# Four quarters of x, K's and V's weights in step, and u's chunks ahead of pv's, in an 8-core hybrid decoder block

## The chip, the cores and the metric

The kernel runs on all 8 cores of one Trainium2 chip. The metric is device microseconds of the slowest core.

## What is computed

A decoder block over 1024 positions of width 1024. From the normed input `h` one projection gives u and v of a gated mixer, q, k and v of a windowed attention, and two gates. The two mixers are merged under the gates, added to x, and a convolution-gated feed-forward block follows.

```python
h = rmsnorm(x, g_mix[l])
proj = jnp.einsum('bsd,de->bse', h, w_in[l])
pu, pv, q, k, v, gate_a, gate_b = jnp.split(proj, splits, axis=-1)
y_a = spatial_gating(jax.nn.gelu(pu), jax.nn.gelu(pv), g_sgu[l], w_s[l], b_s[l])
y_b = swa_sink_attention(q, k, v, sinks[l], rel_bias)      # shapes left out
merged = sigmoid(gate_a) * (y_a @ w_pa) + sigmoid(gate_b) * (y_b @ w_pb)
x = x + merged @ w_out[l]
...
return rmsnorm(x, g_final)
```

`spatial_gating` norms gelu(pv) per position, multiplies it by a lower-triangular 128x128 matrix per group (with a bias), and multiplies the result by gelu(pu).

## The kernel before

Each core computes 128 positions of its own. It holds `EXT` = 258 columns of x: the 128 positions before, 2 positions of halo and its own 128. x lies transposed in `xt`: 8 blocks (`KD`) of 128 features, 258 columns each. All weights (some 60 MB) are read by every core.

**Weights.** They come as units of 128x1024 numbers (4 KB a partition), two units to a chunk of 1 MB, into a ring of 8 buffers (`raw`). `load(c)` (L385) starts chunk c on SyncE's queue; from chunk 8 on it first waits until the units that lay in its buffer are multiplied (`s_unit` counts finished units) or, for units that are split into two parts, until `s_lo` says so. Chunk 0 holds K's and V's weights, 1 and 2 those of q, 3 and 4 those of pv, 5 and 6 those of u (`pu`), from 7 on those of the gates.

**Order of the loads (L395 to L415).** First half of x, two small tables, K's weights, second half of x, V's weights, chunks 1 and 2; then SyncE waits for the bias rows that VectorE makes (`s_rrow`), stores them, and issues chunks 3, 4, 5, the matrix `wsT` of the spatial gating, chunk 6, the loads of the attention's bias band, chunk 7, and the rest. ScalarE's queue loads three small tensors (`bs_row`, `gs_row`, `par`).

**Projections.** `tile` (L910) multiplies one unit by 8 blocks of h. A matmul in float32 shows as two records in the timeline and as one in the order. `pair_job` (L919) does two units (64 columns of blocks, 16 matmuls of 128x130) into one of 4 PSUM slots. Jobs take the slots in turn by their place in `JOBS`: `open_slot(job)` (L902) makes TensorE wait until the job four places earlier is read out (`read_out`, L884). So g1 waits for the copy of g0's result by VectorE, `gate_out(0)`.

**pv** is the exception (L968 to L981): its weights and h are split into a high and a low part of fewer bits. ScalarE makes `w_hi` of each unit (`hi`, L453), VectorE `w_lo` (`lo`, L609), and TensorE does 48 products of 512 columns, 12 for each of 4 units; unit i waits for `s_lo`.

**The order on TensorE** is written out by hand in L929 to L1075: `WARMUP` products of ones, the bias rows of the gated mixer, `WARMUP2` more products of ones, K, the attention's bias rows, V, the sums of x's squares (L953 to L956, which wait for `ssq1`), q0, q1, the transposes of v, pv, `scores`, u0, u1, g0, the four spatial products, halo scores and g1, halo scores and g2, and so on.

**VectorE** (L631 on) makes h (L639, one instruction a block), folds the squares that ScalarE made (L642), stores the bias rows (L644), makes `h_lo`, then 1/rms of the row (L653 to L627), scales k, v and q (`q_out`), makes `w_lo` in two pairs. After pv it waits for ScalarE's gelu and squares (L496, L499), scales `gv` (L706), scales u0 and u1 (`scaled`), masks the band (L731, L733), does the softmax of the first half of the heads (L676 to L685), then `gate_out(0)`, `y_a(0)`, `y_a(1)`, the second softmax.

**ScalarE** after pv: gelu of pv and its squares for two halves, gelu of u0 and u1, then the exponentials.

## Time and profile before

| | us |
|---|---|
| median of 2 runs | 231.62 (231.24 to 231.99) |
| the profiled execution | 231.24 |
| its span, slowest core (core 3) | 229.5 |
| spans of the 8 cores | 227.9 to 229.5 |
| TensorE busy | 221.1 (96%) |
| VectorE busy | 116.3 (51%) |
| ScalarE busy | 82.9 (36%) |
| read from HBM | 61.81 MB, 272 GB/s |

The span runs from the first to the last instruction of a core; the profiled execution's own time is 1.74 us longer than its span. Times in the timeline count from the start of the span. A row's number in square brackets is how long its engine was idle before it, and what released it.

### The profile page before, as it was taken

How to read it: one execution, taken by the hardware profiler on the slowest of the kernel's cores; microseconds unless marked ns; L12 is line 12 of the kernel's file. 1: busy time of each engine (PE TensorE's matmuls, PEld its weight loads, DVE VectorE, ACT ScalarE, POOL GpSimd, SP SyncE). 2: the span in 40 equal slices, each digit the busy share in tenths (PEclk: the TensorE clock that was granted, in tenths of full speed). 3: DMA queues.
4: the chain of work that ended last, by engine and by line, in shares of the span. 5: the costliest groups of instructions: out<-in, count | busy, mean ns of one | idle time of the engine just before them, and what ended most of it. 6: DMA issues, size and time to landing. Idle time of an engine off the chain costs nothing.

```text
span 229.5 us, 4205 instructions; the slowest of 8 cores (227.9 to 229.5 us)
## 1 busy us (share of the span) xinstructions
PE 221.1 (96%) x1700; PEld 207.7 (90%) x1700; DVE 116.3 (51%) x284; ACT 82.9 (36%) x181; POOL 3.6 (2%) x13
## 2 busy tenths in 40 slices
PE   8789999999999999999999999999999999999990
PEld 7679977999997999999999999999999999999970
DVE  0296940259940012423467557646465457645852
ACT  2350331533432312001105553463344453446532
POOL 1001010100000000000000000000000000000000
PEclk9999999999999999999999999999999999999997
DMA  6999999999999788889999898989999999960002
GB/s 125 246 278 301 311 300 316 350 323 328 357 324 336 243 340 274 291 267 206 319 333 358 290 330 273 316 293 314 328 316 341 304 330 307 338 214 0 1 0 91
DMA packets 9641, 62.61 MB, mean 273 GB/s; under 512 B 1256, under 2 KB 1549, under 8 KB 2454
## 3 DMA queue, kind: packets, MB, share of 16 engines
q1 hardware_dynamic: 9324, 62.07, 83.8%
q10 hardware_dynamic: 298, 0.27, 0.4%
q8 instruction: 13, 0.21, 0.4%
q14 instruction: 6, 0.05, 0.1%
HBM read 61.81 MB, written 0.54 MB: 272 GB/s over the span
## 4 chain that ended last, share of the span: by engine, by line
PE 91%; DMA 6%; SPq 1%; DVE 1%; ACT 0%; issue 0%; DVEq 0%
PE ps L916 68%; DMA raw<-in_weights 6%; PE aux L898 4%; PE aux L900 4%; PE aux L899 4%; PE ps L899 2%; PE ps L898 2%; PE ps L900 2%; PE aux L988 1%; PE aux L1007 1%; PE aux L997 1%; PE ps L1021 1%; PE aux L1096 0%; ACT yt L598 0%; PE ps L1041 0%; DVE outbuf L877 0%
## 5 line engine op out<-in xcount | busy, mean ns | idle before, releaser
L916 PEld LDWEIGHTS ps<-h2r,raw 128*128 128x128 f32 x640 | 72.9, 190 | 0.7
L916 PE MATMUL ps<-h2r,raw 128*128 128x130 f32 x640 | 73.1, 275 | 0.0
L916 PE MATMUL ps<-h,raw 128*128 128x130 f32 (+1 forms) x480 | 59.6, 283 | 1.9 <-DMA raw<-in_weights 1.9
L916 PEld LDWEIGHTS ps<-h,raw 128*128 128x128 f32 x480 | 56.6, 190 | 3.8 <-DMA raw<-in_weights 2.2
L613 DVE TENSOR_TENSOR w_lo<-raw,w_hi 128x1024 fp32r<-128x1024 f32 x26 | 31.6, 1223 | 34.2 <-ACT w_hi L459 34.2
L459 ACT ACTIVATE w_hi<-raw 128x1024 fp32r<-128x1024 f32 x26 | 27.0, 1050 | 8.0 <-DMA raw<-in_weights 8.0
L575 ACT ACTIVATE conv<-conv 128x128 f32<-128x128 f32 x22 | 6.8, 310 | 44.7 <-DVE conv L827 44.7
L827 DVE SCALAR_TENSOR_TENSOR conv<-ps,par,conv 128x128 f32<-128x128 f32 x80 | 22.4, 342 | 0.0
L898 PE MATMUL aux<-w_hi,f_lo 128*128 128x512 f32 x44 | 18.1, 412 | 0.0
L899 PE MATMUL aux<-w_lo,f_hi 128*128 128x512 f32 x44 | 17.3, 394 | 0.0
L900 PE MATMUL aux<-w_hi,f_hi 128*128 128x512 f32 x44 | 17.3, 394 | 0.0
L569 ACT ACTIVATE conv<-ps,par 128x128 f32<-128x128 f32 x40 | 15.8, 445 | 0.7 <-PE ps L916 0.7
L916 PE MATMUL ps<-mrg,raw 128*128 128x130 f32 x128 | 14.5, 274 | 0.0
L916 PEld LDWEIGHTS ps<-mrg,raw 128*128 128x128 f32 x128 | 14.4, 190 | 0.0
L711 DVE TENSOR_TENSOR gate<-ps,r 128x260 f32<-128x260 f32 x8 | 3.4, 424 | 17.2 <-PE ps L916 17.2
L552 ACT ACTIVATE sq<-xn 128x260 f32<-128x260 f32 x4 | 1.7, 420 | 25.2 <-DVE xn L780 25.2
L900 PEld LDWEIGHTS aux<-w_hi,f_hi 128*128 128x128 f32 x44 | 8.2, 187 | 2.0
L899 PEld LDWEIGHTS aux<-w_lo,f_hi 128*128 128x128 f32 x44 | 8.3, 188 | 1.6
L898 PEld LDWEIGHTS aux<-w_hi,f_lo 128*128 128x128 f32 x44 | 8.3, 188 | 1.6
L916 PE MATMUL ps<-yt,raw 128*128 128x130 f32 x64 | 7.8, 275 | 0.0
L916 PE MATMUL ps<-yb,raw 128*128 128x130 f32 x64 | 7.8, 274 | 0.0
L841 DVE TENSOR_TENSOR conv<-conv 128x128 f32<-128x128 f32 x22 | 6.4, 291 | 2.8 <-ACT conv L575 0.4
(147 smaller groups left out, 188.2 us busy)
## 6 DMA issues: line engine op xcount, KB each, us to landing
raw<-in_weights SPq DMA_DIRECT2D x55, 1024.0 KB, 9.8
xt<-in_x SPq DMA_DIRECT2D x2, 516.0 KB, 7.0
raw<-in_weights SPq DMA_DIRECT2D x2, 512.0 KB, 10.4
band<-band_rows SPq DMA_DIRECT2D x1, 1024.0 KB
gfin<-in_g_final SPq DMA_DIRECT2D x1, 512.0 KB, 10.7
out_dram<-outbuf SPq DMA_DIRECT2D x1, 352.0 KB, 2.8
wsT<-in_w_s SPq DMA_DIRECT2D x1, 256.0 KB, 15.2
out_dram<-outbuf ACTq DMA_DIRECT2D x1, 160.0 KB, 2.7
```

The lines of the kernel that those rows point to most:

```text
L459: act.activation(w_hi[:, i % RING, :], raw_of(SPLIT[i]), ACT.Copy).then_inc(s_hi, 1)
L569: act.activation(conv[:, p % NC_BUF, e, :], up_of(p)[:, e, HALO:TOK], ACT.Identity, scale=par[:, w + 2:w + 3], bias=par[:, w + 3:w + 4]).t ...
L575: act.activation(t, t, ACT.Silu).then_inc(s_si, 1)
L613: dve.tensor_tensor(w_lo[:, i % RING, :], raw_of(SPLIT[i]), w_hi[:, i % RING, :].bitcast(F32), ALU.subtract).then_inc(s_lo, 1)
L711: dve.tensor_tensor(dst, pair_of(job), over2(r1[:, P:EXT]), ALU.mult).then_inc(done, 1)
L827: op = dve.scalar_tensor_tensor(out=c, in0=up_of(p)[:, e, tap:tap + P], scalar=par[:, w:w + 1], in1=c, op0=ALU.mult, op1=ALU.add)
L841: dve.tensor_tensor(c[:, 0, :], c[:, 0, :], c[:, 1, :], ALU.mult).then_inc(s_f, 1)
L898: pe.matmul(dst, s_lo_ap, m_hi_ap, start=first, stop=False)
L899: pe.matmul(dst, s_hi_ap, m_lo_ap, start=False, stop=False)
L900: return pe.matmul(dst, s_hi_ap, m_hi_ap, start=False, stop=last)
L916: mm = pe.matmul(dst, w_tile(u, at0 + k), acts[:, k, cols], start=k == 0, stop=k == kn - 1)
L988: mm = pe.matmul(aux[:, 2 * g + h // 2, (h % 2) * 2 * P:(h % 2 + 1) * 2 * P], q_sb[rows, h, HALO:TOK], k_sb[rows, 0:2 * P], start=True, st ...
```

## The change

- **Loads.** x comes in four quarters (two blocks each) instead of two halves. K's and V's weights come in four quarters too, each with both units' 256 columns for the same two blocks. The quarters alternate: x, K and V, then the two small tables, x, K and V, and so on. On ScalarE's queue `par` goes first.
- **Order of the chunks.** `CHUNK_ORDER` puts 5 and 6 (u) ahead of 3 and 4 (pv): 5, 6, 3, `wsT`, 4.
- **K and V.** `keys_values` does K's two blocks and V's two blocks of a quarter, in turn. The gated mixer's bias rows stand behind the first quarter, the attention's behind the second. 11 products of ones stand ahead, and the 9 others are gone.
- **Squares.** ScalarE squares a quarter at a time, VectorE folds them in three reductions and two additions in place of one reduction.
- **u ahead of pv.** u0 and u1 stand between q1 and pv, in `JOBS`, on TensorE, in VectorE's `scaled` and in ScalarE's gelu. `done(u)` translates a unit into the count at which it is finished.

```diff
-XPARTS = 2
-XK = KD // XPARTS
+XB = (0, 2, 4, 6, 8)
+WB = (0, 2, 4, 6, 8)
+SUMB = (0, 2, 4, 8)
...
+CHUNK_ORDER = (5, 6, 3, 4)
...
-WARMUP = 12
-WARMUP2 = 9
+WARMUP = 11
...
-JOBS = (["k", "v", "q0", "q1", "pv0", "pv1", "u0", "u1", "g0", "sp0", "sp1", "hs", ...
+JOBS = (["k", "v", "q0", "q1", "u0", "u1", "pv0", "pv1", "g0", "sp0", "sp1", "hs", ...
...
+        def done(u):
+            return (u + KA if U_PV <= u < U_PU else u - KA if U_PU <= u < U_G else u) + 1
...
-            sp.dma_start(xt[:, 0:XK, :], x[:, 0:XK, :]).then_inc(s_x[0], 16)
+            def load_x(i):
+                sp.dma_start(xt[:, XB[i]:XB[i + 1], :], x[:, XB[i]:XB[i + 1], :]).then_inc(s_x[i], 16)
+            def load_kv(i):
+                cols = slice(WB[i] * P, WB[i + 1] * P)
+                sp.dma_start(raw[:, 0, :, cols], weights[0, :, :, cols]).then_inc(s_kv[i], 16)
+            load_x(0)
+            load_kv(0)
             sp.dma_start(rb[0:NBUCKET, :], rel_bias).then_inc(s_rb, 16)
             sp.dma_start(brow[0:NBUCKET + 1, :], bucket_rows).then_inc(s_rb, 16)
-            sp.dma_start(raw[:, 0, U_K, :], weights[0, :, U_K, :]).then_inc(s_kv[U_K], 16)
-            sp.dma_start(xt[:, XK:KD, :], x[:, XK:KD, :]).then_inc(s_x[1], 16)
-            sp.dma_start(raw[:, 0, U_V, :], weights[0, :, U_V, :]).then_inc(s_kv[U_V], 16)
+            load_x(1)
+            load_kv(1)
...
-            for c in range(3, 6):
+            for c in CHUNK_ORDER[0:3]:
                 load(c)
             sp.dma_start(wsT[:, :, :], w_s).then_inc(s_ws, 16)
-            load(6)
+            load(CHUNK_ORDER[3])
...
+            gelu_u(0)
+            gelu_u(1)
             act.wait_ge(s_rc, 1)
-            act.wait_ge(s_unit, U_PV + KA)
+            act.wait_ge(s_unit, done(U_PU - 1))
...
+            gain_x(0, 2)
             dve.wait_ge(s_rb, 32)
             dve.tensor_copy(brow_r[0:NBUCKET + 1, ::-1], brow[0:NBUCKET + 1, :]).then_inc(s_br, 1)
...
+            fold_x(0, ssq1[:, :], s_part)
+            gain_x(2, 4)
+            fold_x(1, msr[:, :], s_part)
+            dve.wait_ge(s_part, 2)
+            dve.tensor_tensor(ssq1[:, :], ssq1[:, :], msr[:, :], ALU.add).then_inc(s_part, 1)
+            gain_x(4, KD)
+            dve.wait_ge(s_part, 3)
+            fold_x(2, msr[:, :], s_part)
+            dve.wait_ge(s_part, 4)
+            dve.tensor_tensor(ssq1[:, :], ssq1[:, :], msr[:, :], ALU.add).then_inc(s_ssq, 1)
...
             q_out(0)
+            q_out(1)
...
+            scaled("u0", u_t[:, 0:2, :], done(U_PU + 1), s_u)
             lo(0, 2)
-            q_out(1)
+            scaled("u1", u_t[:, 2:4, :], done(U_PU + 3), s_u)
             lo(2, KA)
...
+            def keys_values(first, end):
+                if first in WB:
+                    pe.wait_ge(s_kv[WB.index(first)], 16)
+                for u, job in ((U_K, "k"), (U_V, "v")):
+                    for k in range(first, end):
+                        if u == U_K:
+                            pe.wait_ge(s_h, k + 1)
+                        mm = pe.matmul(ps[:, slot(job), 0:EXT], w_tile(u, k), h[:, k, :], start=k == 0, stop=k == KD - 1)
+                    if end == KD:
+                        mm.then_inc(s_unit, 1)
+            keys_values(0, 2)
...
+            pair_job("u0", U_PU, h, slice(P, EXT))
             pe.wait_ge(s_vt, 1)
             for b in range(3):
...
+            pair_job("u1", U_PU + 2, h, slice(P, EXT))
...
             scores()
-            pair_job("u0", U_PU, h, slice(P, EXT))
-            pair_job("u1", U_PU + 2, h, slice(P, EXT))
             gates(0)
```

**TensorE from the end of q1 to the first product of pv, before.** `raw_loaded` is a chunk's landing, `unit_lo_made` the count of `w_lo`.

```order
L916 MATMUL ps<-h,raw 128x130 [waits raw_loaded2]
L916 MATMUL ps<-h,raw 128x130 x7
L964 MATMUL aux<-ident,v_t 128x128 [waits v_scaled]
L964 MATMUL aux<-ident,v_t 128x128
L964 MATMUL aux<-ident,v_t 2x128
L898 MATMUL ps<-w_hi,h_lo 128x512 [waits unit_lo_made,h_lo_made,v_scaled,k_ready]
```

**The same place in the changed kernel:**

```order
L955 MATMUL ps<-h,raw 128x130 [waits raw_loaded5,k_ready]
L955 MATMUL ps<-h,raw 128x130 x7
L955 MATMUL ps<-h,raw 128x130 [waits raw_loaded5]
L955 MATMUL ps<-h,raw 128x130 x7
L1014 MATMUL aux<-ident,v_t 128x128 [waits v_scaled]
L1014 MATMUL aux<-ident,v_t 128x128
L1014 MATMUL aux<-ident,v_t 2x128
L955 MATMUL ps<-h,raw 128x130 [waits raw_loaded6,v_scaled]
L955 MATMUL ps<-h,raw 128x130 x7
L955 MATMUL ps<-h,raw 128x130 [waits raw_loaded6]
L955 MATMUL ps<-h,raw 128x130 x7
L937 MATMUL ps<-w_hi,h_lo 128x512 [waits unit_lo_made,h_lo_made,q_ready]
```

32 matmuls of u (the rows that wait for `raw_loaded5` and `raw_loaded6`, and those behind them) now stand ahead of pv's first product, on either side of the transposes of v.

**TensorE between the scores and the spatial products, before** (the four rows of u0 stand just ahead of these):

```order
L916 MATMUL ps<-h,raw 128x130 [waits raw_loaded6,q_ready]
L916 MATMUL ps<-h,raw 128x130 x7
L916 MATMUL ps<-h,raw 128x130 [waits raw_loaded6]
L916 MATMUL ps<-h,raw 128x130 x7
L916 MATMUL ps<-h,raw 128x130 [waits raw_loaded7,gmlp_v_gelu]
L916 MATMUL ps<-h,raw 128x130 x7
L916 MATMUL ps<-h,raw 128x130 [waits raw_loaded7]
L916 MATMUL ps<-h,raw 128x130 x7
L1020 MATMUL ps<-wsT,gv 128x2 [waits w_s_masked,gmlp_v_normed,gmlp_v_gelu]
```

**The same place in the changed kernel, with the scores at its head:**

```order
L1040 MATMUL aux<-k_sb,q_sb 128x256 [waits mean_square_ready,rsqrt1_row_ready,bias_rows_ready,v_ready,q_ready,k_ready]
L1040 MATMUL aux<-k_sb,q_sb 128x256 x7
L955 MATMUL ps<-h,raw 128x130 [waits raw_loaded7,gmlp_u_scaled]
L955 MATMUL ps<-h,raw 128x130 x7
L955 MATMUL ps<-h,raw 128x130 [waits raw_loaded7]
L955 MATMUL ps<-h,raw 128x130 x7
L1072 MATMUL ps<-wsT,gv 128x2 [waits w_s_masked,gmlp_v_normed,gmlp_u_scaled]
```

Of the three pair jobs between scores and spatial products one is left.

**VectorE from the second half of q to the masking of the band, before:**

```order
L663 TENSOR_TENSOR q_sb<-ps,r_67 128x260 [waits unit_multiplied]
L666 COPY q_halo<-q_sb 128x4 [waits q_ready]
L613 TENSOR_TENSOR w_lo<-raw,w_hi 128x1024 [waits unit_hi_made] x2
L703 TENSOR_SCALAR gv_ms<-gv_ss 128x2 [waits gmlp_v_squared]
L706 TENSOR_SCALAR gv<-gv,gv_r 128x512 [waits gmlp_v_rsqrt]
L706 TENSOR_SCALAR gv<-gv,gv_r 128x512
L711 TENSOR_TENSOR u_t<-ps,r_67 128x260 [waits unit_multiplied] x2
L731 TENSOR_SCALAR band<-band,par 128x1024 [waits band_loaded]
```

**The same place in the changed kernel:**

```order
L700 TENSOR_TENSOR q_sb<-ps,r_67 128x260 [waits unit_multiplied]
L703 COPY q_halo<-q_sb 128x4 [waits q_ready]
L712 TENSOR_TENSOR u_t<-ps,r_67 128x260 [waits unit_multiplied]
L631 TENSOR_TENSOR w_lo<-raw,w_hi 128x1024 [waits unit_hi_made] x2
L712 TENSOR_TENSOR u_t<-ps,r_67 128x260 [waits unit_multiplied]
L631 TENSOR_TENSOR w_lo<-raw,w_hi 128x1024 [waits unit_hi_made] x2
L749 TENSOR_SCALAR gv_ms<-gv_ss 128x2 [waits gmlp_v_squared]
L752 TENSOR_SCALAR gv<-gv,gv_r 128x512 [waits gmlp_v_rsqrt]
L752 TENSOR_SCALAR gv<-gv,gv_r 128x512
L770 TENSOR_SCALAR band<-band,par 128x1024 [waits band_loaded]
```

The two scalings of u (`u_t`) moved from behind `gv` to between the makings of `w_lo`; the masking of the band now follows `gv` directly. In both kernels the first softmax and then `gate_out(0)` follow the masking.

## Rows read from the trace of the kernel before

**Rows 1.** Spans and granted clock of core 3 and core 7.
```profile
core 3: 229.5 us, clock 0.994
...
core 7: 229.5 us, clock 0.992
```

**Rows 2.** The page: the chain that ended last, by engine.
```profile
PE 91%; DMA 6%; SPq 1%; DVE 1%; ACT 0%; issue 0%; DVEq 0%
```

**Rows 3.** Timeline of core 3, first 21 us (start, length, engine, line, idle before).
```profile
5.74 1.14 PE L936 MATMUL aux<-gv,ones 1*128 1x260 f32 x4
...
10.37 3.75 PE L916 MATMUL ps<-h,raw 128*128 128x258 f32 x16 [1.28 <-DMA raw<-in_weights]
...
12.49 3.88 DVE L642 TENSOR_REDUCE ssq<-sq 128x258 f32<-128x2064 f32 x1
...
14.05 1.21 PE L946 MATMUL aux<-rb,u_t 33*128 33x8 f32 x6
...
15.87 3.75 PE L916 MATMUL ps<-h,raw 128*128 128x258 f32 x16 [0.60 <-DMA raw<-in_weights]
...
20.25 7.39 PE L916 MATMUL ps<-h,raw 128*128 128x130 f32 x64
```

**Rows 4.** Stretches of core 3: engines' busy time, PE clock, DMA share, GB/s.
```profile
2.00:8.00 6.00, 6.00 (x37) 5.60 (x36) 0.80 (x4) 2.56 (x6) 0.00 (x0) 1.00 0.92 189
...
26.00:32.00 6.00, 6.00 (x36) 5.17 (x36) 5.23 (x6) 3.53 (x6) 0.00 (x0) 1.00 1.05 306
```

**Rows 5.** Timeline of core 7, TensorE: V, q, first product of pv.
```profile
14.64 3.75 PE L916 MATMUL ps<-h,raw 128*128 128x258 f32 x16
...
19.03 7.39 PE L916 MATMUL ps<-h,raw 128*128 128x130 f32 x64
...
27.69 0.47 PE L898 MATMUL ps<-w_hi,h_lo 128*128 128x512 f32 x1 [0.94 <-DVE w_lo L613]
```

**Rows 6.** Core 3, the third chunk after the bias rows: issue and landing.
```profile
L392 SPq DMA_DIRECT2D raw<-in_weights x1: 430/430/430, 17.8 to 17.8; - x1
...
DMA to landing us min/median/max: 15.0/15.0/15.0
```

**Rows 7.** Core 7, the third chunk after the bias rows: issue and landing.
```profile
L392 SPq DMA_DIRECT2D raw<-in_weights x1: 430/430/430, 17.5 to 17.5; - x1
...
DMA to landing us min/median/max: 13.6/13.6/13.6
```

**Rows 8.** Timeline of core 3: pv's first w_hi, w_lo and product.
```profile
25.10 2.00 ACT L459 ACTIVATE w_hi<-raw 128x1024 fp32r<-128x1024 f32 x2 [3.79 <-DMA raw<-in_weights]
...
26.19 2.36 DVE L613 TENSOR_TENSOR w_lo<-raw,w_hi 128x1024 fp32r<-128x1024 f32 x2 [0.36 <-ACT w_hi L459]
...
27.73 0.48 PE L898 MATMUL ps<-w_hi,h_lo 128*128 128x512 f32 x1
```

**Rows 9.** Timeline of core 3, TensorE after the last product of pv.
```profile
38.78 0.39 PE L900 MATMUL ps<-w_hi,h_hi 128*128 128x512 f32 x1
...
41.03 10.99 PE L916 MATMUL ps<-h,raw 128*128 128x130 f32 x96
...
54.05 3.84 PE L916 MATMUL ps<-h,raw 128*128 128x130 f32 x32
```

**Rows 10.** Timeline of core 3, ScalarE after the last product of pv.
```profile
39.26 1.28 ACT L496 ACT_TABLE_LOAD   x1 [8.34 <-PE ps L900]
```

**Rows 11.** Timeline of core 3, VectorE after the last product of pv.
```profile
44.34 0.88 DVE L706 TENSOR_SCALAR gv<-gv,gv_r 128x512 f32<-128x512 f32 x2 [0.82 <-POOL gv_r L440]
...
48.83 0.74 DVE L731 TENSOR_SCALAR band<-band,par 128x1024 f32<-128x1024 f32 x1
...
53.32 0.42 DVE L711 TENSOR_TENSOR gate<-ps,r 128x260 f32<-128x260 f32 x1
```

**Rows 12.** DMA queues: packets, MB, share of 16 engines over the span.
```profile
q1 hardware_dynamic: 9324, 62.07, 83.8%
q10 hardware_dynamic: 298, 0.27, 0.4%
```

More of the change, by code:

```diff
@@ L245, in hybrid_block @@
         s_par = sem("params_loaded")
-        s_x = [sem(f"x_loaded{i}") for i in range(XPARTS)]
+        s_x = [sem(f"x_loaded{i}") for i in range(len(XB) - 1)]
         s_rb = sem("bias_table_loaded")
-        s_kv = [sem("k_weights_loaded"), sem("v_weights_loaded")]
+        s_kv = [sem(f"kv_weights_loaded{i}") for i in range(len(WB) - 1)]
         s_gmlp = sem("gmlp_rows_loaded")
@@ L477, in _ @@
             act.activation(gs_col[:, :], aux[:, S1, 2 * TOK:2 * TOK + KA], ACT.Copy).then_inc(s_gmc, 1)
-            for i in range(XPARTS):
+            for i in range(1, len(XB) - 1):
                 square_x(i)
@@ L631, in _, with gain_x, fold_x @@
             dve.memset(one[:, :], 1.0).then_inc(s_one, 1)
+            dve.wait_ge(s_par, 16)
+            dve.tensor_scalar(nsink[:, :], par[:, C_SINK:C_SINK + NS], -1.0, None, ALU.mult)
+            def gain_x(first, end):
+                for k in range(first, end):
+                    if k in XB:
+                        dve.wait_ge(s_x[XB.index(k)], 16)
+                    dve.tensor_scalar(h[:, k, :], xt[:, k, :], par[:, C_GMIX + k:C_GMIX + k + 1], None,
+                                      ALU.mult).then_inc(s_h, 1)
+            def fold_x(n, dst, done):
+                ks = slice(SUMB[n], SUMB[n + 1])
+                dve.wait_ge(s_sq, XB.index(SUMB[n + 1]))
+                dve.tensor_reduce(dst, sq[:, ks, :].rearrange("p k n -> p n k"), AX_X, ALU.add).then_inc(done, 1)
+            gain_x(0, 2)
             dve.wait_ge(s_rb, 32)
             dve.tensor_copy(brow_r[0:NBUCKET + 1, ::-1], brow[0:NBUCKET + 1, :]).then_inc(s_br, 1)
-            dve.wait_ge(s_par, 16)
-            dve.tensor_scalar(nsink[:, :], par[:, C_SINK:C_SINK + NS], -1.0, None, ALU.mult)
-            for k in range(KD):
-                if k % XK == 0:
-                    dve.wait_ge(s_x[k // XK], 16)
-                dve.tensor_scalar(h[:, k, :], xt[:, k, :], par[:, C_GMIX + k:C_GMIX + k + 1], None,
-                                  ALU.mult).then_inc(s_h, 1)
-            dve.wait_ge(s_sq, XPARTS)
-            dve.tensor_reduce(ssq1[:, :], sq[:, :, :].rearrange("p k n -> p n k"), AX_X, ALU.add).then_inc(s_ssq, 1)
+            fold_x(0, ssq1[:, :], s_part)
[8 more added lines that the diff above has]
+            dve.tensor_tensor(ssq1[:, :], ssq1[:, :], msr[:, :], ALU.add).then_inc(s_ssq, 1)
             dve.wait_ge(s_bm, 1)
@@ L669, in _, with scaled @@
             q_out(0)
+            q_out(1)
+            def scaled(job, dst, unit, ready):
+                dve.wait_ge(s_unit, unit)
+                dve.tensor_tensor(dst, pair_of(job), over2(r1[:, P:EXT]), ALU.mult).then_inc(ready, 1)
+            scaled("u0", u_t[:, 0:2, :], done(U_PU + 1), s_u)
             lo(0, 2)
-            q_out(1)
+            scaled("u1", u_t[:, 2:4, :], done(U_PU + 3), s_u)
             lo(2, KA)
@@ L931, in _ @@
                 pe.matmul(aux[:, VT, 0:P], ones[:, :], ones[:, :], start=True, stop=True)
+            def keys_values(first, end):
+                if first in WB:
+                    pe.wait_ge(s_kv[WB.index(first)], 16)
+                for u, job in ((U_K, "k"), (U_V, "v")):
+                    for k in range(first, end):
+                        if u == U_K:
[4 more added lines that the diff above has]
+            keys_values(0, 2)
             pe.wait_ge(s_const, 5)
@@ L938, in _ @@
             pe.transpose(aux[:, S1, 2 * TOK:2 * TOK + KA], gs_row[0:KA, :], ident[0:KA, 0:KA]).then_inc(s_gmT, 1)
-            for _ in range(WARMUP2):
-                pe.matmul(aux[:, VT, 0:P], ones[:, :], ones[:, :], start=True, stop=True)
-            pe.wait_ge(s_kv[0], 16)
-            tile(U_K, ps[:, slot("k"), 0:EXT], h, slice(0, EXT), ready=s_h).then_inc(s_unit, 1)
+            keys_values(2, 4)
             pe.wait_ge(s_rb, 32)
@@ L948, in _ @@
             mm.then_inc(s_bm, 1)
-            pe.wait_ge(s_kv[1], 16)
-            tile(U_V, ps[:, slot("v"), 0:EXT], h, slice(0, EXT)).then_inc(s_unit, 1)
+            for k in range(4, KD, 2):
+                keys_values(k, k + 2)
             pe.wait_ge(s_gmc, 1)
```

31 lines of the change are left out of this document (15 added, 16 removed).

## The prediction

> **What bounds the kernel now.** I read the spans first: cores 3 and 7 both have 229.5 us at a granted clock of 0.99, so TensorE's clock plays no part [rows 1]. Then the chain that ended last: 91% of it is TensorE, 6% is DMA [rows 2]. The reader is to see that nearly every microsecond is TensorE's own work, and that the one DMA stretch stands at the start. So an edit can win only where TensorE waits, and any new wait of TensorE costs its full length. The first 21 us of core 3 show the DMA stretch [rows 3]: K's products wait 1.28 us for weights, V's begin at 15.87 when their weights land, q0 at 20.25. Core 7, which ends as late, waits for nothing at V (14.64), has q0 at 19.03, and loses 0.94 us later, at the first product of pv, which waits for `w_lo` [rows 5]. Last I read what feeds the pieces that change places: when the chunks land [rows 6 to 8], and what ScalarE and VectorE do after pv [rows 9 to 11].
>
> **The start: quarters, K and V side by side.** The bytes ahead of the end of V's weights are the same. The stretch from 2 to 8 us moves 189 GB/s [rows 4]; the first quarters with `par` are 0.63 MB, 3.3 us at that rate, so from about 2 us on they are in by 5.3, and at the latest by 6.5. TensorE's work from there is K and V (3.75 + 3.75), the mixer's bias rows (1.14) and the attention's (1.21) [rows 3]: 9.85 us, so V can end at 16.4 where nothing lands late. On core 3 the last quarter lands with V's weights of before, 15.87, and half of one job's time, four matmuls of sixteen for both, is left: 1.88 us, end at 17.75 instead of 19.62. From V's end to q0 it was 0.63 us. q0 begins at 18.4 instead of 20.25 on core 3 (1.85 us earlier), at some 17.3 instead of 19.03 on core 7, taking 0.9 us for the squares' sums.
>
> The squares: VectorE's one reduction of 3.88 us [rows 3] becomes 0.97 + 0.97 + 1.94, and two additions of some 0.4 each; behind the last quarter of x stand two gains, 1.94 and 0.4 us, about 3 us together. That quarter is queued ahead of the last weights, so TensorE's last 1.88 us and the landing between them cover most of it; if that cover goes, q0 is up to 1 us later. The products of ones that go (9) were filler in a wait. The reordered `par`, the small squares on ScalarE and the extra issues on SyncE cost nothing as long as DMA stays busy (its share is 0.92 in this stretch [rows 4]).
>
> New is a packet of 1 KB (K and V) in place of 4 KB, and of 2 KB (x) in place of 4. The trace has no 1 KB loads. ScalarE's queue moved 298 packets of 906 B on average in 0.4% of 16 x 229.5 us, 49 ns each; SyncE's 9324 of 6657 B in 83.8%, 330 ns each [rows 12]: 54 against 50 ns per KB, so 8% more for 2.1 MB, 0.3 to 0.8 us. The lower end is 0, since the bytes are the same. The far end is the rate falling again: 189 GB/s with halves against 306 with whole chunks [rows 4], so 117 with quarters, and 2.1 MB take 17.9 us instead of 11.1, 6.8 us more. I take 0.3, by the small packets' own row.
>
> The Trainium skill speaks against this edit: its page "DMA: Bandwidth & Descriptors", section Bandwidth, asks for transfers of 1 MiB and more, with 0.95 us for 64 KB and 6.15 us for 1 MB. An estimate between these two figures gives 2.0 us for 256 KB and 3.4 us for 512 KB, hence 2.4 us more for eight quarters than for four halves; the sum by it would be the third rival below at a third of its price, 235.4 us. The small packets of this trace do not bear it out, with 54 ns per KB [rows 12], though none of them is a load of 256 KB.
>
> **u ahead of pv.** This is where the gain meets the queue of chunks. TensorE now wants chunk 5, chunk 6, then chunk 3 split in two. From q0's start to the moment TensorE was ready for pv it took 26.75 - 19.03 = 7.72 us [rows 5], and u0 and u1 are 64 of 96 records of 10.99 us, 7.3 us [rows 9]. So it is ready for pv at 18.4 + 15.0 = 33.4 on core 3 and at 32.3 on core 7. Chunk 3 is now third behind the bias rows. The third landed at 17.8 + 15.0 = 32.8 on core 3 [rows 6], and at 17.5 + 13.6 = 31.1 on core 7 [rows 7]; DMA is busy all the time there (share 1.05 [rows 4]), and neither the bytes ahead nor the issue behind the bias rows change. Then come one `w_hi` (half of 2.00) and one `w_lo` (half of 2.36), 2.3 us with the gaps [rows 8], 2.4 taken. pv can begin at 35.2 (core 3) and 33.5 (core 7): **a new wait of 1.8 and 1.2 us**, which eats the early start. In the queue behind pv's first product stand all later products; ScalarE's and VectorE's other work waits for nothing it delays. Chunk 5, first in line, lands at 25.1 [rows 8] against a need at 25.9; a wait there would only shorten the later one. pv takes 27.73 to 39.17, 11.4 us [rows 8, 9]. It ends at 46.6 on core 3, against 39.17 + 7.3 = 46.5 for the same work before: +0.1. On core 7 it ends at 44.9 against 27.69 + 11.4 + 7.3 = 46.4: -1.5.
>
> **Behind pv.** 7.3 us of TensorE work that covered the other engines is gone. Before, with E = 39.17 as pv's end, `gv` was ready at 45.22 (E + 6.05), and ScalarE's table load of 1.28 us stood in that path [rows 10, 11]. The gelu of u now comes first and takes the load with it: `gv` at E + 4.8. TensorE has scores and one pair job, about 5.5 us, ahead of the spatial products: no wait. But VectorE then masks the band at once and does the first softmax before `gate_out(0)`: from 48.83 to 53.74, 4.9 us without a pause [rows 11], so `gate_out(0)` ends at E + 9.7. g1 needs g0's slot, and that copy frees it. TensorE came to g1 at 54.05, E + 14.9; without u it comes at E + 7.6 [rows 9]. **A second new wait, 2.0 us.** Before, the copy ended at 53.74, just in time. Further on, VectorE's next deadlines shift by 4.9 us and more against TensorE's 7.3 - 2.0 = 5.3, with slack. Later chunks are issued by the freeing of buffers in the same order; the wait of chunk 12 for the last `w_lo` comes later, behind a queue that still holds several chunks.
>
> **Sum.** Core 3: +0.1 + 2.0 = +2.1 us. Core 7: -1.5 + 2.0 = +0.5 us. With 0.3 for the packets, and since a core that is served as late as core 3 need not be there in each execution, I take +1.4 for the slowest core. The profiled execution has 231.24, 1.74 over its span, so it becomes 232.6; it stands 0.38 below the median of the two runs, and from 231.62 it is **233.0 us**, 0.6% slower: no difference of 2%, which is about what a measurement of this kernel can tell from no change.
>
> **The rivals.**
> - *Chunk 3 comes in time.* If the smaller transfers keep DMA fuller from 2 to 8 us (its share there is 0.92, and its rate 189 against 306 [rows 4]), all later chunks land earlier, and pv begins when TensorE is ready. That takes 1.2 us off core 7: +0.5 - 1.2 = -0.7, or 230.9 us. For it speaks the low early rate; against it the near full share.
> - *g1 is not held.* If VectorE comes to `gate_out(0)` sooner, by a shorter path to `gv`, the 2.0 us go: 231.0 us. Against it: its work there is in one fixed order, and each duration is in the rows.
> - *Slower: the quarters run at a lower rate.* The place is K's and V's weights; the price is up to 6.8 us, carried through chunks 1, 2, 5, 6 to chunk 3, since the queue has no slack before pv. Half of it makes 236.4, the whole 239.8. It passes 2% once chunk 3 lands over 3.2 us later than the third did. For it speaks 189 against 306 GB/s; against it the 54 against 50 ns per KB.
> - *The clock drops in the new waits.* At 1.2 GHz a pair job of 3.6 us takes twice that: 236.6. Against it: after the wait of 1.28 us at K the clock stayed 1.00 [rows 3, 4].
>
> **Chances.** The forecast with both waits 0.58; chunk 3 in time 0.2; g1 not held 0.12; lower rate 0.06; clock 0.04. The forecast's own bounds are +0.2 and +2.8 us (231.8 to 234.4). The range reaches to the first rival below and to a small part of the third above: 230.5 to 235.5 us. Faster by over 2% would need 4.6 us, more than all waits at the start give: 0.01. Slower by over 2% is most of the lower rate, part of the clock: 0.06. Within 2%: 0.93.
>
> **What would show it.** Right: q0 begins at 17.3 to 18.7; the first product of pv has 1 to 2 us of idle before it, released by `w_lo`; the first matmul of g1 has some 2 us, released by VectorE's `gate`; the table load stands ahead of u's gelu; from g1 on TensorE is unbroken, some 170 us to its end. Wrong: pv's first product without idle (chunk 3 in time), V's last quarter landing beyond 17 (lower rate), a stretch with a clock under 1.00 before the end, or a wait at the later transposes of the probabilities.

## The result and the profile after

The changed kernel takes 238.14 us (median of 11 runs, 236.72 to 239.68); the kernel before took 232.32 us in the runs beside it. The ratio is 1.0264 (95% interval 1.0224 to 1.0305): **slower by 2.6%**. The forecast was 233.0 us with a range of 230.5 to 235.5; the result lies 2.6 us above the range. The profiled execution took 237.66 us. Some executions of every kernel run one die at a lower clock and take longer (254.66 us in one of the ten of the kernel before); the ratios leave them out.

Spans and granted clock of three cores after (before: 228.9 us for core 0, [rows 1] for core 3, 227.9 us for core 6):

```profile
core 0: 231.9 us, clock 0.993
...
core 3: 233.5 us, clock 0.979
...
core 6: 235.9 us, clock 0.975
```

Before, the slowest core had 229.5 us at 0.994. Now the cores differ by 4 us, and a lower clock goes with a longer span, though not strictly.

TensorE of core 3 at the start, after (start, length, engine, line, idle before; it answers to [rows 3]; the view ends at 24 us, so the last row shows only the beginning of q0):

```profile
6.56 2.01 PE L980 MATMUL ps<-h,raw 128*128 128x258 f32 x8 [0.72 <-DMA raw<-in_weights]
...
11.70 3.30 PE L980 MATMUL ps<-h,raw 128*128 128x258 f32 x8 [2.04 <-DMA raw<-in_weights]
...
16.18 3.75 PE L980 MATMUL ps<-h,raw 128*128 128x258 f32 x16
...
20.57 3.60 PE L955 MATMUL ps<-h,raw 128*128 128x130 f32 x30
```

K begins 3.8 us earlier, and q0 still begins 0.32 us later (20.57 against 20.25). The second quarter is waited for 2.04 us, and its 8 records then take 3.30 us where the first 8 took 2.01: most of them run at half clock (1.2 instead of 2.4 GHz). The same stretches of core 3 (as [rows 4]; the clock is the column after POOL's):

```profile
2.00:8.00 6.00, 5.28 (x27) 4.92 (x26) 1.65 (x5) 2.12 (x3) 0.00 (x0) 1.00 0.93 164
8.00:14.00 6.00, 3.96 (x15) 2.85 (x14) 2.47 (x7) 2.00 (x6) 0.00 (x0) 0.85 0.92 234
...
26.00:32.00 6.00, 6.00 (x56) 5.97 (x55) 1.17 (x4) 0.00 (x0) 0.00 (x0) 1.00 1.01 309
```

From 2 to 8 us DMA moved 189 GB/s before [rows 4], now 164 at the same share of busy time (0.93 against 0.92): the engines are as busy and move less. In the mean of the eight cores it is 211 GB/s before and 179 after, at a share of 0.90 and 0.87; core 1 alone shows no difference. Later, from 26 to 32 us, where whole chunks are under way, core 3's rate is 306 before [rows 4] and 309 after.

The two new waits that were forecast, on core 1 (pv) and core 6 (pv, then g1; the row at 20.87 is again cut by the end of its view):

```profile
36.56 0.47 PE L937 MATMUL ps<-w_hi,h_lo 128*128 128x512 f32 x1 [2.03 <-DVE w_lo L631]
```

```profile
11.94 3.38 PE L980 MATMUL ps<-h,raw 128*128 128x258 f32 x8 [3.05 <-DMA raw<-in_weights]
...
20.87 4.38 PE L955 MATMUL ps<-h,raw 128*128 128x130 f32 x37
...
36.50 0.47 PE L937 MATMUL ps<-w_hi,h_lo 128*128 128x512 f32 x1 [0.77 <-DVE w_lo L631]
...
57.59 6.74 PE L955 MATMUL ps<-h,raw 128*128 128x130 f32 x32 [1.86 <-DVE gate L712]
...
64.58 3.84 PE L955 MATMUL ps<-h,raw 128*128 128x130 f32 x32
```

pv waited for `w_lo` on six of eight cores, 0.24 to 2.03 us. Before, four cores (0, 1, 4 and 7) already waited there, 0.25 to 0.94 us; in the mean of the eight the wait grew from 0.35 to 0.78 us. g1 waited 1.84 to 1.86 us on all eight. What the forecast had left out is the length of the row that follows the wait: the 32 records of g1 take 6.74 us, where 3.84 is their length at full clock [rows 9] and two rows further down. Windows of core 6 around it:

```profile
50.00:56.00 6.00, 5.73 (x50) 5.32 (x49) 4.27 (x7) 2.06 (x4) 0.70 (x1) 1.00 1.02 339
56.00:64.00 8.00, 6.41 (x31) 6.41 (x32) 7.69 (x19) 3.04 (x12) 0.00 (x0) 0.57 1.00 335
```

A granted clock of 0.57 of full speed over 8 us, with 1.00 before: most of that stretch is at 1.2 instead of 2.4 GHz. Six of eight cores (2 to 7) show it, g1 taking 5.28 to 6.74 us; cores 0 and 1 don't.

**Where core 6's 8.0 us come from** (227.9 to 235.9): q0 later by 2.17 us (20.87 against 18.70), wait at pv 0.77, wait at g1 1.86, g1 at half clock 2.90 (6.74 - 3.84). That is 7.7. Of the last 0.3 us, 0.2 is that u's two jobs add 7.4 us between q0 and the scores and free only 7.2 us behind the scores. Core 6 was 1.6 us below the slowest core before, so the slowest core's span grew by 6.4 us (229.5 to 235.9).

VectorE of core 6 behind pv, and ScalarE's table load, which now falls into pv (as [rows 10, 11]):

```profile
52.63 0.75 DVE L770 TENSOR_SCALAR band<-band,par 128x1024 f32<-128x1024 f32 x1
...
53.54 2.01 DVE L722 SCALAR_TENSOR_TENSOR sc<-aux,band 128x1024 f32<-128x1024 f32 x1
55.58 1.22 DVE L726 TENSOR_REDUCE mx<-sc 128x4 f32<-128x1024 f32 x1
...
57.12 0.42 DVE L712 TENSOR_TENSOR gate<-ps,r 128x260 f32<-128x260 f32 x1
```

```profile
40.70 1.28 ACT L514 ACT_TABLE_LOAD   x1
41.99 0.73 ACT L514 ACTIVATE u_t<-u_t 128x260 f32<-128x260 f32 x2
```

The band's mask and the first softmax stand without a pause ahead of `gate_out(0)`, and the table load moved ahead of u's gelu, both as forecast.

### The profile page after: what moved, and what is told of

It reads as the page before. It is cut to its first block, busy times and chain, and to the rows that moved or that the text cites. A ratio compares the mean times of both kernels' runs of the same rounds, so it can differ in the third digit from the quotient of the medians.

```text
span 235.9 us, 4179 instructions; the slowest of 8 cores (231.9 to 235.9 us)
## 1 busy us (share of the span) xinstructions
PE 223.8 (95%) x1680; PEld 209.4 (89%) x1680; DVE 117.3 (50%) x288; ACT 83.3 (35%) x183; POOL 3.6 (2%) x13
## 4 chain that ended last, share of the span: by engine, by line
PE 78%; DMA 10%; DVE 5%; SPq 2%; ACT 2%; issue 1%; POOL 0%; DVEq 0%; ACTq 0%
PE ps L955 58%; DMA raw<-in_weights 6%; PE aux L937 4%; PE aux L939 4%; PE aux L938 4%; DMA xt<-in_x 4%; PE ps L937 2%; PE ps L939 2%; PE ps L938 2%; DVE sc L722 1%; DVE msr L665 1%; PE aux L1059 1%; PE aux L1049 1%; SPq L406 1%; ACT yt L524 1%
## 5 line engine op out<-in xcount | busy, mean ns | idle before, releaser
L955 PE MATMUL ps<-h,raw 128*128 128x130 f32 x448 | 55.2, 285 | 1.9 <-DVE gate L712 1.9
L955 PEld LDWEIGHTS ps<-h,raw 128*128 128x128 f32 x448 | 53.7, 199 | 2.8 <-DVE gate L712 2.1
L937 PE MATMUL aux<-w_hi,f_lo 128*128 128x512 f32 x44 | 18.1, 412 | 0.0
L938 PE MATMUL aux<-w_lo,f_hi 128*128 128x512 f32 x44 | 17.3, 394 | 0.0
L939 PE MATMUL aux<-w_hi,f_hi 128*128 128x512 f32 x44 | 17.3, 394 | 0.0
L955 PE MATMUL ps<-mrg,raw 128*128 128x130 f32 x128 | 14.5, 274 | 0.0
L955 PEld LDWEIGHTS ps<-mrg,raw 128*128 128x128 f32 x128 | 14.4, 190 | 0.0
L980 PE MATMUL ps<-h,raw 128*128 128x258 f32 x32 | 9.1, 441 | 3.1 <-DMA raw<-in_weights 3.1
L980 PEld LDWEIGHTS ps<-h,raw 128*128 128x128 f32 x32 | 6.5, 212 | 4.5 <-DMA raw<-in_weights 3.3
```

Source lines behind the costliest of these rows:

```text
L937: pe.matmul(dst, s_lo_ap, m_hi_ap, start=first, stop=False)
L938: pe.matmul(dst, s_hi_ap, m_lo_ap, start=False, stop=False)
L939: return pe.matmul(dst, s_hi_ap, m_hi_ap, start=False, stop=last)
L955: mm = pe.matmul(dst, w_tile(u, at0 + k), acts[:, k, cols], start=k == 0, stop=k == kn - 1)
L980: mm = pe.matmul(ps[:, slot(job), 0:EXT], w_tile(u, k), h[:, k, :], start=k == 0, stop=k == KD - 1)
```

## The experiments

Three questions: what the wait at g1 and the clock behind it cost, what the quarters cost, and whether a version keeps u ahead without the price. Theory A is the wait at g1 with the clock's loss behind it, B the later stream of DMA. A landing is the start of an issue plus its time to landing, and every landing given is the mean of the eight cores.

### 1. g1 and the clock

**g0 copied out ahead of the first softmax** (changed kernel otherwise):

```diff
+            gate_out(0)
             softmax(0, P, G, 0, own_scores(0), ...)
-            gate_out(0)
```

> The changed kernel with one move on VectorE: g0's result is copied out ahead of the first softmax, not behind it. Theory A (the loss behind pv is the wait of 1.85 us for that copy at g1, and the half clock that follows it on six of eight cores): both go, 1.9 us and another 1.7 to 3.4 us on the slowest core, so 238.1 becomes 233.5 to 234.5, ratio to the kernel before 1.005 to 1.010; g1 starts without idle, no stretch under full clock between 50 and 65 us. Theory B (small packets have made the DMA stream late, and the wait at g1 only hides a DMA wait behind it): stays at 237 to 238. Theory C (the clock falls because of the wait at pv's start or at K and V): only 1.9 us go, 236.2.

Measured: ratio 1.0124 (1.0021 to 1.0227). No wait at g1 and full clock behind it on all cores, but a new wait of 1.25 us on all cores where the first probabilities are transposed:

```profile
62.74 1.09 PE L1049 MATMUL aux<-ident,sc 128*128 128x128 f32 x8 [1.25 <-DVE sc L742]
```

The clock stayed full behind this wait. By the ratios half of the loss is gone, though the interval is wide; the waits are only 0.6 us shorter, and g1's 32 records take 3.84 us on all eight cores, so the rest of the gain is put down to the clock.

**Seven products of ones in the wait at g1:**

```diff
             halo_scores(0)
+            for _ in range(7):
+                pe.matmul(ps[:, slot("hs"), 3 * P:4 * P], ones[:, :], ones[:, :], start=True, stop=True)
             gates(1)
```

> The changed kernel with 7 products of ones (0.25 us each, 1.8 us) put into the wait of g1; they compute nothing that is used. Theory A: the wait stays as long, 1.85 us from halo score to g1, but the clock stays full after it, so 1.7 to 3.4 us come back on the slowest core: 235.0 to 236.4, ratio 1.012 to 1.018. Theory C (the clock falls for another reason): 238, and g1's 32 records again take 5.3 to 6.7 us on most cores.

Measured: ratio 1.0143 (1.0068 to 1.0217). Core 6, where the filler ends as the gate's copy does:

```profile
52.48 1.83 PE L1098 MATMUL ps<-ones 128*128 128x128 f32 x14
54.40 3.84 PE L955 MATMUL ps<-h,raw 128*128 128x130 f32 x32
```

g1 starts no earlier than in the changed kernel (9.7 us behind the first score on every core of both), yet its 32 records take 3.84 us on all eight cores. So it is the idleness here, not the work that follows, that takes the clock. The two ratios, 1.0264 and 1.0143, differ by 1.2% or 2.8 us; their intervals leave that uncertain by some 2 us, so whether it is more than the wait of 1.85 us itself isn't shown.

**u ahead alone** (kernel before, halves, u moved as in the change):

```diff
+            pair_job("u0", U_PU, h, slice(P, EXT))
             pe.wait_ge(s_vt, 1)
...
+            pair_job("u1", U_PU + 2, h, slice(P, EXT))
             open_slot("pv0")
```

> The kernel before with u's chunks and products ahead of pv's, and x, K and V as before (halves, K then V, both groups of products of ones). Theory A: pv begins 0 to 0.9 us earlier than its shifted place, then the wait of 1.85 us at g1 and a clock loss of 1.7 to 3.4 us on some cores: 235.0 to 237.0, ratio 1.012 to 1.02. Theory B (the quarters' DMA is the whole loss): 232.3, ratio 1.00.

Measured: ratio 1.0173 (1.0088 to 1.0258). g1 waited 1.84 to 1.86 us on all cores; the half clock followed on six of them and not on cores 3 and 5. Cores 4 and 5:

```profile
54.64 6.78 PE L921 MATMUL ps<-h,raw 128*128 128x130 f32 x32 [1.84 <-DVE gate L679]
```

```profile
54.50 3.84 PE L921 MATMUL ps<-h,raw 128*128 128x130 f32 x32 [1.86 <-DVE gate L679]
```

The same wait, with and without the loss: it isn't the wait's length alone that decides. What else decides is not shown. u's new place costs 1.7% with no quarters at all. Chunks landed as before (the third behind the bias rows at 31.0 us).

### 2. The quarters

**Quarters alone** (changed kernel, u behind pv again, chunks in the old order):

```diff
-CHUNK_ORDER = (5, 6, 3, 4)
+CHUNK_ORDER = (3, 4, 5, 6)
...
-            pair_job("u0", U_PU, h, slice(P, EXT))
             pe.wait_ge(s_vt, 1)
```

> The changed kernel with u's chunks and products behind pv's again, so the quarters alone. Theory A: chunk 3 lands about 2 us later than before (it is the first behind the bias rows, which landed 24.6 to 27.4 after the change, against 22.6 to 25.1), pv begins 1 to 2 us later, no wait at g1: 233.3 to 234.5, ratio 1.004 to 1.010. Theory B: 237 to 238. If the quarters do what they are for and only u's place is wrong: 231, ratio 0.995.

Measured: ratio 1.0116 (1.0049 to 1.0182). q0 began at 18.4 to 23.5 us, against 18.6 to 20.3 before. TensorE of core 0:

```profile
8.88 3.81 PE L981 MATMUL ps<-h,raw 128*128 128x258 f32 x8 [2.77 <-DMA raw<-in_weights]
12.62 2.10 PE L989 MATMUL aux<-gv,ones 1*128 1x260 f32 x4
```

The first quarter comes 2.77 us late, and the bias rows behind it take 2.10 us instead of 1.14 [rows 3].

**Nine products of ones again** (changed kernel, ahead of the second quarter):

```diff
+            for _ in range(9):
+                pe.matmul(aux[:, VT, 0:P], ones[:, :], ones[:, :], start=True, stop=True)
             keys_values(2, 4)
```

> The changed kernel with 9 products of ones (2.3 us) put back between the mixer's bias rows and the second quarter of K and V; they compute nothing that is used. Theory D (at the start too the clock halves because TensorE waits 1 to 3 us for quarters, as it did on cores 3, 6 and 7 after the change): no stretch under full clock before 25 us on most cores, pv's first product at 34.5 to 36 on every core (limited by the landing of chunk 3), time 237 to 238 since the wait at g1 and its clock loss stay: ratio 1.02 to 1.027. Rival (the start's clock falls for a reason that TensorE's idle time doesn't set): two to four cores again with a half clock between 8 and 20 us.

Measured: ratio 1.0267 (1.018 to 1.0355). At the start six cores kept the full clock; cores 3 and 6 waited at the *first* quarter, ahead of the filler, and lost it. The slowest core decides, so nothing was won. At g1, where the wait of 1.85 us stayed on all cores, only three of eight lost the clock this time.

**Packets of 2 KB for K's and V's quarters** (host lays chunk 0 out by quarters):

```diff
-                cols = slice(WB[i] * P, WB[i + 1] * P)
-                sp.dma_start(raw[:, 0, :, cols], weights[0, :, :, cols]).then_inc(s_kv[i], 16)
+                cols = slice(2 * WB[i] * P, 2 * WB[i + 1] * P)
+                sp.dma_start(raw0[:, cols], weights[0].rearrange("p a d -> p (a d)")[:, cols]).then_inc(s_kv[i], 16)
```

> The changed kernel with chunk 0 laid out by quarters in memory and in the buffer, so that a quarter of K's and V's weights is 128 packets of 2 KB instead of 256 of 1 KB; same bytes, same number of transfers, same order. Theory S (the small packets make the chunks late): the last quarter lands about 1 us and the first chunk behind the bias rows about 2 us earlier than after the change (mean of the cores 15.4 and 26.3), and pv begins 1 to 1.5 us earlier; ratio 1.015 to 1.02. Theory N (the number of transfers, their issue and their interleaving make them late): landings as after the change within 0.5 us, ratio 1.022 to 1.03.

Measured: ratio 1.0259 (1.019 to 1.0328), and the weights came later still (17.2 us against 15.4; why is not shown). The theory that packets of 1 KB are the cause fell.

**x in quarters, K and V whole** (kernel before):

```diff
-XPARTS = 2
+XPARTS = 4
```

> The kernel before with only x in four quarters (two, then K's weights, then two, then V's), its packets 2 KB; K and V whole, TensorE and VectorE as before. Theory S: V's weights land as before (mean 14.3) or up to 0.3 us later, first chunk behind the bias rows at 24.2 to 24.6, time 232 to 233, ratio 1.00. Theory N: two more transfers of the six that the change adds cost a third of its delay, V's weights at 14.7, the first chunk at 24.9, ratio 1.00 to 1.005.

Measured: ratio 1.005 (0.9993 to 1.0107), which leaves open whether this is slower at all. V's weights came 0.6 us and chunk 1 1.2 us later, four cores waited for `w_lo` by 0.5 to 1.5 us (four cores before, 0.25 to 0.94), and three lost the clock behind waits of 0.8 to 1.8 us at V.

**Halves side by side** (changed kernel with four transfers, as many as before):

```diff
-XB = (0, 2, 4, 6, 8)
-WB = (0, 2, 4, 6, 8)
+XB = (0, 4, 8)
+WB = (0, 4, 8)
```

> The changed kernel with halves instead of quarters, x and K with V side by side: four transfers as before, of 516 and 512 KB (packets of 4 KB for x, 2 KB for the weights), folds in two halves. Theory N (the count of transfers decides): last weights at 14.3 to 14.6 us, chunk 1 at 17.5 to 17.9, the first chunk behind the bias rows at 24.2 to 24.8, the third at 31.1 to 31.6, waits for w_lo at pv of 0.8 us where the quarters have 1.3, and with 1.85 us at g1 and the clock's loss behind it a ratio of 1.017, as with u's order alone. Theory P (that weights of K and V come in turn, in packets under 4 KB, decides): last weights over 15 us, the third chunk over 32.4, ratio 1.025.

Measured: ratio 1.0387 (1.0338 to 1.0436), the worst of all, though the weights landed at 14.4 us as before. K and V side by side need half of both at once; core 1 of this kernel:

```profile
9.72 3.81 PE L971 MATMUL ps<-h,raw 128*128 128x258 f32 x8 [4.40 <-DMA raw<-in_weights]
```

All eight cores waited 3.1 to 4.4 us here, most ran at half clock behind it, and q0 began at 21.6 to 27.1 us. The forecast of 1.017 overlooked that.

**x's quarters issued by ScalarE:**

```diff
-            load_x(0)
             load_kv(0)
...
+            load_x(0)
             act.dma_start(par[:, :], params).then_inc(s_par, 16)
+            load_x(1)
```

> The changed kernel with x's four quarters issued by ScalarE (its queue already carries three small loads); SyncE keeps K's and V's quarters and all else, so it has four issues fewer ahead of chunk 1. The kernel before had its last K or V weights at 14.3 us, chunk 1 at 17.5, the first chunk behind the bias rows at 24.2, the third at 31.1; the changed one 15.4, 19.1, 26.3 and 33.0 (means of eight cores). Theory I (the issuing engine: one SyncE issue of a quarter takes some 0.6 us, and one of core 6 took 2.4): with the issues shared out the weights are in by 14.5 and chunk 1 by 17.8, the third chunk at 31.5, and the time falls by 1 to 1.5 us from the changed kernel, ratio to before 1.02. Theory R (eight small transfers keep the DMA engines at a lower rate, whoever issues them): the last weights at 15 to 16, chunk 1 at 19, the third at 33, ratio 1.026. Against both a third: x is no longer in turn with the weights, so the first products may wait longer.

Measured: ratio 1.0373 (1.031 to 1.0435). The weights landed at 17.1 us, 1.7 later than in the changed kernel, with four issues fewer ahead of them on SyncE. So the issuing engine is not what delays the weights: the last of them were issued at 4.1 us instead of 6.3 and landed later. The Trainium skill, page "Trainium Kernel Development and Optimization", section Key Constraints, says that loads of all queues share the same 16 DMA engines and that a second issuer saves issue time only; the trace agrees, with the last weights issued 2.3 us earlier and landed 1.7 us later. It also shows what the order of issue can cost: `par`, which VectorE needs for h, now stands behind x's first quarter and landed at 7.9 us in the mean instead of 4.8. All eight cores waited for h ahead of K's first products, 0.9 to 3.5 us. VectorE of core 1:

```profile
9.00 0.17 DVE L651 TENSOR_SCALAR nsink<-par 128x10 f32<-128x10 f32 x1 [8.07 <-DMA par<-in_params]
```

So this kernel's 1.0373 can't be put down to the issuing engine alone.

**The kernel before, once more**, as a control:

> The kernel before, once more, as a control for where chunks land and for the clock on this chip. If landings vary from chip to chip or run to run by as much as the changed kernel differs (1.1 us for the last K or V weights, 2 us for the third chunk behind the bias rows), the comparison of landings says nothing; theory: they repeat within 0.4 us in the mean of eight cores, at 14.3, 17.5, 24.2 and 31.1 us, with full clock on all cores.

Measured: 234.12 us, landings within 0.3 us of the first trace. The clock did not hold: core 5 waited for x and lost it.

```profile
14.10 3.58 PE L916 MATMUL ps<-h,raw 128*128 128x258 f32 x8 [2.25 <-DVE h L639]
```

```profile
14.00:20.00 6.00, 5.90 (x20) 4.75 (x21) 5.83 (x7) 2.64 (x3) 0.00 (x0) 0.72 0.75 246
```

So the kernel before has this loss too, on some core of some executions (its runs here went from 231.2 to 234.3 us), and the trace on which the prediction rests showed none.

**Two chunks issued ahead of the bias rows** (changed kernel):

```diff
+            load(5)
+            load(6)
             sp.wait_ge(s_rrow, 1)
...
-            for c in CHUNK_ORDER[0:3]:
-                load(c)
+            load(3)
```

> The changed kernel, with chunks 5 and 6 issued ahead of SyncE's wait for the bias rows. Theory Q (the queue runs dry: these chunks are issued at 18.0 us, when chunk 2 has 3.8 us to go, and the first lands 4.5 us after chunk 2 where 1 MB takes 3.2 to 3.5): the first lands 3.2 to 3.5 us after chunk 2, at 25.1 instead of 26.3, the third at 31.8 instead of 33.0; pv's waits for w_lo (up to 2 us) shrink to under 0.5; 1.85 us at g1 and its half clock stay; ratio 1.02. Theory R (only the small transfers' count delays, nothing is lost at the issue): landings as in the changed kernel, ratio 1.026.

Measured: ratio 1.028 (1.0241 to 1.0318). The third chunk landed at 31.8 us, as Theory Q has it (the queue runs dry before the chunks behind the bias rows are issued), and the first at 25.8 instead of 25.1. The time did not follow: waits for `w_lo` of 0.4 to 0.8 us stayed on three cores, and all eight had the half clock behind g1.

Landings of all these, us:

| kernel | transfers of x, K, V | last K or V weights | chunk 1 | chunk 2 | first chunk behind the bias rows, issue / landing | third |
|---|---|---|---|---|---|---|
| before | 4 | 14.3 | 17.5 | 20.3 | 16.3 / 24.2 | 31.1 |
| before, again | 4 | 14.5 | 17.7 | 20.4 | 16.6 / 24.3 | 31.1 |
| halves side by side | 4 | 14.4 | 17.6 | 20.1 | 20.2 / 26.7 | 34.1 |
| x in quarters | 6 | 14.9 | 18.7 | 21.8 | 16.2 / 25.3 | 31.6 |
| changed | 8 | 15.4 | 19.1 | 21.8 | 18.0 / 26.3 | 33.0 |
| packets of 2 KB | 8 | 17.2 | 20.2 | 22.8 | 19.3 / 27.6 | 34.2 |
| x by ScalarE | 8 | 17.1 | 20.4 | 22.8 | 20.0 / 27.2 | 34.1 |
| changed, two issued first | 8 | 14.9 | 18.8 | 22.2 | 9.7 / 25.8 | 31.8 |

Two steps make the changed kernel's third chunk 1.9 us late. The smaller transfers put chunk 2 at 21.8 instead of 20.3: 1.5 us. The chunks behind the bias rows are issued 1.7 us later, and from chunk 2 to the third it is 11.2 instead of 10.8 us: 0.4 us. The halves separate the two: chunk 2 as before (20.1), the issue at 20.2 us, and 14.0 us to the third. With two chunks issued first it is 9.6 us. What of a quarter costs, its count or x's packets of 2 KB, isn't separated: in every kernel with x in quarters both change together.

### 3. u ahead without the waits

**g0 first, and the band masked early** (u ahead, halves):

```diff
+            dve.wait_ge(s_band, 16 * (1 + G))
+            dve.tensor_scalar(band[:, P:2 * P, :], band[:, P:2 * P, :], par[:, C_MASK:C_MASK + 1], None, ALU.add)
             dve.wait_ge(s_gvs, 2)
```

> The kernel before with u ahead of pv (halves as before), g0 copied out ahead of the first softmax, and the band masked in VectorE's idle time ahead of gv. Theory A: no wait at g1; at the first transposes of the probabilities the wait of 1.25 us that the first experiment showed shrinks by the masking's 0.9 to some 0.35; no clock loss; the waits of 0.8 to 0.9 us for w_lo that cores 0, 1 and 7 had before are gone or smaller. Spans 227.5 to 229.5, time 231 to 232.5, ratio 0.993 to 1.003. If u ahead of pv costs in itself: 1.01 or more.

Measured: ratio 1.0073 (1.0025 to 1.012), no clock lost on any core, no wait at g1 or pv, but the 1.25 us at the transposes stayed to the hundredth. My theory of what sets it was wrong: `gate_out(0)` waits for g0's end, so 0.9 us of work taken away ahead of it only became idle time (VectorE stands idle for 1.06 us ahead of it).

**And the first scores' scaling ahead of gv:**

```diff
+            biased(own_scores(0), band[:, :, 0:G].rearrange("p j h -> p h j"), sc[:, 0, :, :])
             dve.wait_ge(s_gvs, 2)
```

> The kernel before with u ahead, g0 copied out ahead of the first softmax and the band masked early (that gave 1.007 with one wait left, 1.25 us at the first transposes of the probabilities), and now the first step of the first softmax (scaling and bias of the scores, 2.0 us on VectorE) ahead of gv, where VectorE stood idle for 7.6 us. Theory: the chain from gate_out(0) to the second half's probabilities sets that wait, so 2.0 us off it remove all 1.25 us; no wait at g1 or at the transposes, no half clock behind them, ratio 1.000 to 1.003. Rival: gv comes later because of it (scores end, then 2.0 us), and the spatial products wait up to 0.5 us. Rival that u ahead can gain: waits for w_lo (0.8 us on some cores) gone as well, ratio 0.997.

Measured: ratio 1.0031 (0.9999 to 1.0063). VectorE and TensorE of core 1:

```profile
48.91 2.01 DVE L687 SCALAR_TENSOR_TENSOR sc<-aux,band 128x1024 f32<-128x1024 f32 x1 [7.78 <-PE aux L1003]
...
52.71 0.43 DVE L679 TENSOR_TENSOR gate<-ps,r 128x260 f32<-128x260 f32 x1
```

```profile
62.83 1.04 PE L1012 MATMUL aux<-ident,sc 128*128 128x128 f32 x8
```

Two microseconds now lie in VectorE's idle time, and the transposes wait for nothing. gv comes 1.1 us later behind the scores than in the version above, of which 0.22 us show as idle time at the spatial products.

**And two chunks issued ahead of the bias rows:**

> The mended version without quarters (u ahead, g0 copied out first, band masked and first scores scaled ahead of gv; 1.003 with waits for w_lo of 0.4 to 1.6 us left on three cores), now with chunks 5 and 6 issued ahead of the bias rows. Theory Q: the first of them lands at 23.6 us instead of 24.4, the third at 30.3 instead of 31.2, so the waits at pv go on most cores, and the ratio is 0.998 to 1.001. Theory R: landings and ratio unchanged, 1.003. No version of this order can go below before by more than the 0.8 to 0.9 us that some cores of before waited at pv, so 0.996 at the best.

Measured: ratio 1.0003 (0.9965 to 1.0041). The third chunk landed at 29.7 us (31.2 without it), and no core waits for `w_lo` any more; core 5, which waited 1.57 us without this step:

```profile
32.95 0.48 PE L911 MATMUL ps<-w_hi,h_lo 128*128 128x512 f32 x1
```

This is the best version with u ahead, and it only equals the kernel before, within 0.4%.

**The quarters, with all later waits mended** (without the two early issues):

> The changed kernel with its quarters, and the later waits mended as in the version of 1.003: no wait at g1 nor at the transposes of the probabilities, no half clock behind pv. What stays is the price of the quarters. If prices add: the quarters alone gave 1.012 and the mended order 1.003, so 1.012 to 1.015; waits for quarters of 1 to 3 us and half clock between 8 and 20 us on several cores, waits for w_lo up to 2 us. Rival (the start's loss hides behind a wait further on and comes out only with u ahead): 1.020.

Measured: ratio 1.0079 (1.003 to 1.0127), below the 1.012 to 1.015 that adding up gives, though the interval reaches their lower end. Core 3 shows what the quarters were for: q0 at 17.18 us. It then waits 1.00 us at pv for `w_lo`.

```profile
17.18 10.97 PE L962 MATMUL ps<-h,raw 128*128 128x130 f32 x96
...
33.04 0.47 PE L944 MATMUL ps<-w_hi,h_lo 128*128 128x512 f32 x1 [1.00 <-DVE w_lo L631]
```

Other cores had q0 at 18.1 to 21.7 us. From 1.0264 to 1.0079 is what the waits behind pv and their clock cost. The quarters together with both the mended order and the two early issues were not tried.

## Why the prediction was wrong

- **The wait at g1** was right in place, releaser and size: forecast 2.0 us, measured 1.84 to 1.86 on all cores. So was the table load's new place, and that TensorE runs on behind g1's second job as before.
- **The wait at pv** was right in place and releaser, on six cores of eight, 0.24 to 2.03 us against 1.8 and 1.2. On cores 3 and 7, for which it was worked out, it is nil: core 3 was ready for pv at 35.4 us instead of the forecast 33.4, later than `w_lo`, and core 7 later still. Where the wait did appear, it was not by the landings and times that it was worked out from, so its nearness in size is in part luck.
- **The clock: this step failed.** The forecast dismissed the drop, with 0.04 for it, because the clock had stayed at 1.00 behind a wait of 1.28 us [rows 3, 4]. One wait that cost nothing was taken for a rule, and a longer one in another place was judged by it. The runs: behind the 1.85 us at g1, half clock on six of eight cores in the changed kernel and with u ahead alone, and on 44 of the 56 cores of the seven kernels that kept this wait (three to eight of each eight); behind 1.25 us at the transposes, on none; with filler in the wait, on none. The rival put 3.6 us on the drop, and core 6 shows 2.9; its total of 236.6 us was still 1.5 us short. The sign of being wrong that the prediction named, a stretch under full clock, is there.
- **The start: this step failed too.** Forecast was q0 at 17.3 to 18.7 us; it came at 19.0 to 21.8. The mean is 20.0 against 18.9 before, 1.1 us later instead of some 1.8 earlier. The failing terms: "the last quarter lands with V's weights of before" (it landed 1.1 us later, chunk 1 1.6 later; I took 0.3 from 54 against 50 ns per KB, a figure per packet at a steady flow [rows 12]), and "TensorE's work from there" as if each quarter were there when needed. Seven cores waited 1.1 to 3.1 us for one. Three of them then show a granted clock of 0.5 to 0.6 for some microseconds (cores 3, 6 and 7). On cores 2 and 5 the first quarter's 8 records took 3.56 and 3.42 us instead of 2.01, though the clock column gives 1.00 there. The third rival had this mechanism with a price that was too high (3.4 to 6.8 us at chunk 3, where 1.9 were measured) and a chance of 0.06. That the 9 products of ones could go at no cost was near enough: back in place they left six cores at full granted clock there, against five without, and the time the same.
- **The page against the row.** The Trainium skill's page "DMA: Bandwidth & Descriptors", section Bandwidth, asks for transfers of 1 MiB and more, and the estimate from its two figures was 2.4 us more for eight quarters than for four halves. In direction the runs agree: 1.1 us at the weights and 1.6 at chunk 1, between that estimate and my 0.3. The page's 6.15 us for a transfer of 1 MB is not the step between two of them in one queue here: chunk 1 landed 3.2 us behind V's weights before. That I set the warning aside for a row on other transfers was the same fault as with the clock.
- **The sum.** +1.4 us was forecast, +5.8 measured in the medians. Of the 5.1 us between 233.0 and 238.1, 0.7 is the kernel before, which has 232.32 us here and had 231.62 in the two runs of the forecast. On the slowest core the terms are 2.2 (start) + 0.8 (pv) + 1.9 (g1) + 2.9 (clock). Of these the forecast had the second and third, within 1 and 0.2 us. Its first rival, chunk 3 in time at 230.9 us, was priced on core 7 alone: core 3's own terms (+2.1 - 1.8) leave +0.3, so 231.9.
